# VectorE weights and sums five value pages of four samples; TensorE reads the sum

## What was changed

For samples 0 to 3, pages 0 to 4 of the sample are no longer read by TensorE. VectorE multiplies each in place by its weights (a value for each position and head, broadcast over 64 columns) and adds pages 1 to 4 to page 0: pages 0 and 1 in job 4b, 2 and 3 in job 4b + 1, page 4 in job 4b + 2. Eleven pages and the sum then make three quads: pages 5 to 8 in job 4b + 1, 9 to 12 in job 4b + 2, 13 to 15 and the sum in job 4b + 3; job 4b has none. The sum is read with a matrix of ones (and zeros). Pages are loaded in the order of their need, over eight slots, each page into the slot that is listed free earliest. Samples 4 to 7 keep four quads each, beside the heads.

```diff
+SUMMED, EARLY = 5, NS // 2
+VALUE_QUADS, QUAD_AT, SUM_AT, _need, _free = [], {}, {}, {}, {}
+for _b in range(NS):
+    _first = NPG * _b
+    _pages = list(range(_first, _first + NPG))
+    if _b < EARLY:
+        for _i, _at in enumerate((0, 0, 1, 1, 2)):
+            SUM_AT[_first + _i] = 4 * _b + _at
+            _need[_first + _i] = 4 * _b + _at + 0.1 * (_i + 1)
+            _free[_first + _i] = _need[_first + _i] + 0.2
+        _pages = _pages[SUMMED:] + [_first]
+    for _q in range(len(_pages) // QUAD):
+        _at = 4 * _b + _q + (1 if _b < EARLY else 0)
+        QUAD_AT[_at] = len(VALUE_QUADS)
+        VALUE_QUADS.append(tuple(_pages[QUAD * _q:QUAD * (_q + 1)]))
+        for _n in VALUE_QUADS[-1]:
+            _need.setdefault(_n, _at + 0.8)
+            _free[_n] = _at + 0.9
+QUAD_OF = {n: q for q, pages in enumerate(VALUE_QUADS) for n in pages}
+VALUE_ORDER = sorted(_need, key=lambda n: (_need[n], n))
+VALUE_PLACE = {n: i for i, n in enumerate(VALUE_ORDER)}
+_until = {s: -8 + i for i, s in enumerate(SLOT_OF[-8:]) if s != 7} | {8: -0.5}
+for _n in VALUE_ORDER:
+    _s = min(_until, key=lambda s: (_until[s], s))
+    _until[_s] = _free[_n]
+    SLOT_OF.append(_s)
...
-                    sp.wait_ge(S("v_used"), (before - NSB - NPAGES) // QUAD + 1)
+                    n = VALUE_ORDER[before - NSB - NPAGES]
+                    if n in QUAD_OF:
+                        sp.wait_ge(S("v_used"), QUAD_OF[n] + 1)
+                    else:
+                        sp.wait_ge(S("v_added"), sums_through(n))
...
+            def sum_values(job):
+
+                for n in (n for n in SUM_AT if SUM_AT[n] == job):
+                    b, j, e = n // NPG, n % NPG, NSB + NPAGES + VALUE_PLACE[n]
+                    c = (j * NS // 2 + b // 2) * ZC + b % 2 * 2 * SH
+                    at, total = slot[SLOT_OF[e]][:], slot[SLOT_OF[NSB + NPAGES + VALUE_PLACE[n - j]]][:]
+                    dve.wait_ge(S("zs_out"), 4)
+                    dve.wait_ge(S(f"slot_in{SLOT_OF[e]}"), 16 * SLOT_TURN[e])
+                    by_head = at.rearrange("p (h d) -> p h d", d=HD)
+                    own.then(nc.vector.tensor_tensor(by_head, by_head, zs[:, c:c + SH].unsqueeze(2).to_broadcast([P, SH, HD]),
+                                                     ALU.mult))
+                    if j:
+                        nc.vector.tensor_tensor(total, total, at, ALU.add).then_inc(S("v_added"), 1)
+                        dve.wait_ge(S("v_added"), sums_through(n))
...
             for i in range(24):
                 u = i % 8
                 j = PHASES["g1"][0] + i
                 if 8 <= i < 23:
                     split_lo(j + 1)
...
+                if i >= 8:
+                    sum_values(i - 8)
...
-            def value_quad(m0):
+            def value_quad(q):
+
+                pages = VALUE_QUADS[q]
+                b = pages[0] // NPG
+                summed = b < EARLY and pages[-1] % NPG == 0
...
+                if summed:
+                    pe.wait_ge(S("v_added"), sums_through(pages[-1] + SUMMED))
...
                 for t in range(2):
-                    for g in range(QUAD):
-                        c = ((j0 + g) * NS // 2 + b // 2) * ZC + b % 2 * SH
-                        last = nc.tensor.matmul(pp[3][32 * g:32 * g + 32, t, :], zs[:, c:c + 32],
-                                                slot[SLOT_OF[e0 + g]][:, t * 512:(t + 1) * 512],
-                                                start=(j0 == 0 and b % 2 == 0), stop=(j0 == NPG - QUAD and b % 2 == 1),
-                                                skip_group_check=True)
+                    for g, n in enumerate(pages):
+                        c = (n % NPG * NS // 2 + b // 2) * ZC + b % 2 * SH
+                        weights = onesum[:, b % 2 * SH:b % 2 * SH + SW] if summed and g == QUAD - 1 else zs[:, c:c + SW]
+                        last = nc.tensor.matmul(pp[3][32 * g:32 * g + 32, t, :], weights,
+                                                slot[SLOT_OF[NSB + NPAGES + VALUE_PLACE[n]]][:, t * 512:(t + 1) * 512],
+                                                start=first, stop=last_one, skip_group_check=True)
                 last.then_inc(S("v_used"), 1)
...
-                    value_quad(QUAD * (i - 8))
+                    if i - 8 in QUAD_AT:
+                        value_quad(QUAD_AT[i - 8])
```

More of the change, by code:

```diff
@@ L83 @@
 SLOT_OF += [n % 4 if n < FEW else (n - FEW) % 8 for n in range(NPAGES)]
[L84 to L87, removed]
+QUAD = 4
+SUMMED, EARLY = 5, NS // 2
[24 more added lines that the diff above has]
+    SLOT_OF.append(_s)
 SLOT_TURN, SLOT_LAST = [], []
@@ L92 @@
     SLOT_LAST.append(_before[-1] if _before else None)
-QUAD = 4
 PAIR_BUF, PAIR_TURN = {}, {}
@@ L189, in tiles_before, with quads_through, sums_through @@
     return max((tiles_through(i) for i in range(1, j) if set(banks_of(i)) & set(banks_of(j))), default=0)
-QUADS = NPAGES // QUAD
-PER_TWO = 2 * NPG // QUAD
+def quads_through(b):
+    return sum(pages[0] // NPG // 2 <= b for pages in VALUE_QUADS)
+def sums_through(n):
+    return sum(i % NPG and i <= n for i in SUM_AT)
 class Steps:
@@ L257, in build @@
         samT = new("samT", [P, NS, KT])
+        off_biasrow = top[0]
         biasrow = new("biasrow", [1, P])
+        onesum = at("onesum", [P, ZC], F32, off_biasrow)
         biasbc = new("biasbc", [P, SH])
@@ L510, in load_page @@
             def load_page(n):
-                idx = sp.value_load(ptab[0:1, n % NPAGES:n % NPAGES + 1], min_val=0, max_val=cache_k.shape[0] - 1)
+                page = n if n < NPAGES else VALUE_ORDER[n - NPAGES]
+                idx = sp.value_load(ptab[0:1, page:page + 1], min_val=0, max_val=cache_k.shape[0] - 1)
                 slot_free(NSB + n)
@@ L624, in _ @@
             pool.wait_ge(S("s_used"), S_WIDE)
-            nc.gpsimd.memset(attT[:], 0.0).then_inc(S("att_zero"), 1)
+            nc.gpsimd.memset(attT[:], 0.0).then_inc(S("masks"), 1)
             for j in range(PHASES["v"][0], PHASES["K"][0]):
@@ L629, in _ @@
             pool.wait_ge(S("a_t"), 4)
-            nc.gpsimd.memset(zs[:].rearrange("p (n k h) -> p n k h", k=3, h=SH)[:, :, 1], 0.0).then_inc(S("zs_pad"), 1)
+            own.did(nc.gpsimd.memset(onesum[:], 1.0))
+            own.wait()
+            own.then(nc.gpsimd.memset(onesum[:, SH:2 * SH], 0.0))
+            nc.gpsimd.memset(zs[:].rearrange("p (n k h) -> p n k h", k=3, h=SH)[:, :, 1], 0.0).then_inc(S("masks"), 1)
             for i in range(4):
@@ L1364, in _ @@
             attm = attmask[:].bitcast(I32).unsqueeze(1).to_broadcast([P, TB, P])
-            dve.wait_ge(S("att_zero"), 1)
+            dve.wait_ge(S("masks"), 2)
             for u in range(8):
@@ L1436, in _ @@
                 score_pages(j)
+            def sum_values(job):
[11 more added lines that the diff above has]
+                        dve.wait_ge(S("v_added"), sums_through(n))
             def sample_rows(b):
-                dve.wait_ge(S("v_used"), (b + 1) * PER_TWO)
+                dve.wait_ge(S("v_used"), quads_through(b))
                 nc.vector.tensor_tensor(ob[:].rearrange("p (h d) -> p h d", d=HD),
@@ L1466, in _ @@
                     split_lo(j + 1)
-                quad = i - 8
-                done = quad // PER_TWO - 1 if quad > 0 and quad % PER_TWO == 0 else None
+                done = 0 if i == 16 else None
+                if i >= 8:
+                    sum_values(i - 8)
                 if done is not None:
@@ L2067, in values @@
                 last.then_inc(S("o_p"), 1)
-            def value_quad(m0):
-                b, j0 = m0 // NPG, m0 % NPG
-                e0 = NSB + NPAGES + m0
-                for e in range(e0, e0 + QUAD):
+            def value_quad(q):
+                pages = VALUE_QUADS[q]
+                b = pages[0] // NPG
+                summed = b < EARLY and pages[-1] % NPG == 0
+                first, last_one = q == (quads_through(b // 2 - 1) if b >= 2 else 0), q == quads_through(b // 2) - 1
+                for n in pages:
+                    e = NSB + NPAGES + VALUE_PLACE[n]
                     pe.wait_ge(S(f"slot_in{SLOT_OF[e]}"), 16 * SLOT_TURN[e])
-                if j0 == 0 and b and b % 2 == 0:
+                if summed:
+                    pe.wait_ge(S("v_added"), sums_through(pages[-1] + SUMMED))
+                if first and b:
                     pe.wait_ge(S("so1_used"), b // 2)
                 for t in range(2):
-                    for g in range(QUAD):
-                        c = ((j0 + g) * NS // 2 + b // 2) * ZC + b % 2 * SH
-                        last = nc.tensor.matmul(pp[3][32 * g:32 * g + 32, t, :], zs[:, c:c + 32],
-                                                slot[SLOT_OF[e0 + g]][:, t * 512:(t + 1) * 512],
-                                                start=(j0 == 0 and b % 2 == 0), stop=(j0 == NPG - QUAD and b % 2 == 1),
-                                                skip_group_check=True)
+                    for g, n in enumerate(pages):
```

(12 more changed lines are left out.)

## The program it belongs to

```python
def one_block(args):
    qblk, pos = args
    z = jnp.einsum('bqhd,bkhd->bhqk', qblk, k).astype(jnp.float32) * scale + bias_f
    mask = k_pos[None, :] < pos[:, None]
    log_keep = jnp.where(mask, jax.nn.log_sigmoid(-z), 0.0)
    later = lax.cumsum(log_keep, axis=3, reverse=True) - log_keep
    a = jnp.where(mask, jnp.exp(jax.nn.log_sigmoid(z) + later), 0.0)
    return jnp.einsum('bhqk,bkhd->bqhd', a.astype(v.dtype), v)
...
k_past = cache_k[page_table].reshape(db, n_pages * PAGE_SIZE, SB_HEADS, SB_HD)
v_past = cache_v[page_table].reshape(db, n_pages * PAGE_SIZE, SB_HEADS, SB_HD)
```

## Baseline

| what | value |
|---|---|
| time, median of 3 runs | 893.49 us (893.46 to 893.99) |
| the profiled execution: its time, its span | 891.69 us, 890.0 us |
| PE, DVE, ACT, POOL busy, whole span | 95%, 62%, 51%, 31% |
| granted TensorE clock, 532 to 662 us | 1.00 |
| 532.0 to 548.5 us (two jobs, 16.5 us): PE, DVE busy | 16.50 us, 3.85 us |
| same stretch: DMA share, rate | 0.96, 336 GB/s |
| value matmuls L2080, whole span | x480, 61.5 us busy |

### Its profile

The page is one execution under the profiler, slowest core; times in us unless marked ns, Lnnn a source line. Parts: engine busy times, 40 slices in busy tenths (PEclk is TensorE's granted clock), DMA queues, the critical chain, the costliest instruction groups (busy, mean ns, idle before and its releaser), DMA issues.

```text
span 890.0 us, 14818 instructions
## 1 busy us (share of the span) xinstructions
PE 846.0 (95%) x5057; PEld 586.4 (66%) x5057; DVE 553.3 (62%) x678; ACT 456.5 (51%) x1529; POOL 277.9 (31%) x149
## 2 busy tenths in 40 slices
PE   5999999999999999999998999999989999999995
PEld 3666667767754444454487878778744444799995
DVE  4555475679856869989995632232267777555553
ACT  5611382236658677759772422212288766444433
POOL 3000000865776998994970000000100000021110
PEclk9999999999999999999999999999999999999997
DMA  9799868656599998988995069998898879221202
GB/s 332 273 372 399 314 228 286 215 156 216 187 311 368 377 329 306 333 330 312 344 385 189 1 234 327 357 342 305 306 331 296 320 272 362 101 95 49 95 1 96
DMA packets 109531, 232.52 MB, mean 261 GB/s; under 512 B 7473, under 2 KB 66680, under 8 KB 109456
## 3 DMA queue, kind: packets, MB, share of 16 engines
q1 hardware_dynamic: 50992, 172.16, 53.1%
q10 hardware_dynamic: 58464, 59.41, 20.0%
HBM read 220.41 MB, written 11.14 MB: 260 GB/s over the span
## 4 chain that ended last, share of the span: by engine, by line
PE 71%; DVE 8%; DMA 7%; ACT 6%; issue 4%; POOL 2%; SPq 1%; ACTq 0%; POOLq 0%; DVEq 0%
PE pp L1659 18%; PE pp L1646 15%; PE pp L1662 9%; PE pp L2080 6%; PE pp L2037 4%; DMA s<-in_state_gla_dram 3%; POOL slot L621 2%; PE pp L2064 2%; DMA slot<-in_cache_k_dram 2%; PE pp L1623 2%; PE pp L1643 2%; PE pp L2051 2%; PE pp L1674 2%; DMA slot<-in_cache_v_dram 1%; ACT slot L827 1%
## 5 line engine op out<-in xcount | busy, mean ns | idle before, releaser
L621 POOL TENSOR_TENSOR slot<-slot,qb 128x1024 f32<-128x1024 f32 x95 | 246.9, 2629 | 101.8 <-DMA slot<-in_cache_k_dram 62.9
L1307 DVE TENSOR_REDUCE zall<-slot 128x16 f32<-128x1024 f32 x99 | 119.1, 1215 | 21.7 <-POOL slot L621 20.6
L1122 DVE TENSOR_TENSOR w_lo<-w_raw,w_hi 128x1024 fp32r<-128x1024 f32 x57 | 80.0, 1405 | 68.0 <-ACT w_hi L671 67.8
L827 ACT ACTIVATE slot<-slot 128x64 f32<-128x64 f32 x464 | 111.0, 241 | 20.5 <-POOL slot L621 20.5
L671 ACT CAST w_hi<-w_raw 128x1024 fp32r<-128x1024 f32 x58 | 60.5, 1045 | 79.0 <-PE pp L1662 47.1
L827 ACT ACTIVATION_READ_ACCUMULATOR slot<-slot 128x1 f32 x464 | 87.1, 188 | 0.0
L1646 PE MATMUL pp<-xn,w_raw 128*128 128x512 f32 x192 | 84.3, 593 | 0.5 <-ACT xn L682 0.5
L1646 PE MATMUL pp<-xn,w_unsplit 128*128 128x512 f32 x192 | 83.9, 592 | 0.0
L1662 PE MATMUL pp<-xa_hi,w_hi 128*128 128x512 f32 x200 | 81.5, 407 | 1.9 <-DVE w_lo L1122 1.9
L1659 PE MATMUL pp<-xb_hi,w_hi 128*128 128x260 f32 x384 | 78.9, 287 | 1.1 <-DVE w_lo L1122 0.9
L1662 PE MATMUL pp<-xa_hi,w_lo 128*128 128x512 f32 x200 | 79.2, 396 | 0.0
(11 more groups left out here) (321 smaller groups left out, 1435.8 us busy)
## 6 DMA issues: line engine op xcount, KB each, us to landing
slot<-in_cache_k_dram SPq DMA_DIRECT2D x128, 512.0 KB, 5.9
slot<-in_cache_v_dram SPq DMA_DIRECT2D x120, 512.0 KB, 5.8
w_raw<-in_gla_w_in_dram ACTq DMA_DIRECT2D x12, 1024.0 KB, 8.7
slot<-in_gla_w_in_dram SPq DMA_DIRECT2D x24, 512.0 KB, 9.4
w_raw<-in_w_kv_dram ACTq DMA_DIRECT2D x8, 1024.0 KB, 10.9
w_raw<-in_w_ple_gate_dram ACTq DMA_DIRECT2D x6, 1024.0 KB, 5.3
s<-in_state_gla_dram SPq DMA_DIRECT2D x1, 4096.0 KB, 27.3
out_dram<-s ACTq DMA_DIRECT2D x4, 1024.0 KB, 10.1
```

The source lines that it names most:

```text
L621: nc.gpsimd.tensor_tensor(slot[s][:], slot[s][:], qb[:, (n // NPG) % 2, :], ALU.mult).then_inc(S("k_mul_pool"), 1)
L827: ins = nc.scalar.activation(part, part, ACT.Copy, accum_out=zall[:, n % NPG, b * SH + h:b * SH + h + 1])
L1122: nc.vector.tensor_tensor(lo, raw, hi.bitcast(F32), ALU.subtract).then_inc(S("w_split"), 1)
L1307: nc.vector.tensor_reduce(zall[:, n % NPG, b * SH:(b + 1) * SH], at.rearrange("p (h d) -> p h d", d=HD), AX.X, ALU.add).then_inc(S("k_used ...
```

## Measured

The kernel now needs 1.3% more time.

The changed kernel takes 905.47 us (median of four runs, 898.86 to 906.96) against 893.48 us (887.79 to 893.99) for the kernel before on the same chip: a ratio of 1.0133, with a 95% interval of 1.0099 to 1.0167. It is slower by 1.3%. The profiled execution is the longest of the four: it took 906.96 us, its span is 905.1 us, and the mean granted clock over it is 0.981, against 0.983 to 0.987 in the other three.

What follows compares the result with a forecast made beforehand. TensorE was taken to set the pace beside the second layer's keys and values. From 893.5 us, 7.6 us saved on quads and 8.4 us of new page waits gave +0.8 us: 894.3 us, range 888.5 to 898.5 us.

Steps and rivals of the forecast that it cites:

- What TensorE gets back: Beside the second layer's keys and values: four value quads fewer, one for each of samples 0 to 3, 7.6 us less.
- VectorE has room: Beside the second layer's keys and values: VectorE is busy 1.9 us per 8.2 us period; nine 1.22 us operations per sample fit.
- Late pages: Quad with pages 9 to 12: pages 10 to 12 get slots late, have 5 us, need 6 to 9; 8.4 us waits.
- The step that failed: TensorE's sum beside the second layer's keys and values: 8.4 us of new waits against 7.6 us saved, +0.8 us.
- The way out that I named: Page loads for samples 0 to 3: each lands in 3.6 us, waits shrink to about 1 us each, time 889.9 us.

## Looking back

### Why the prediction missed

It forecast 894.3 us, about no change, with a range up to 898.5 us; the kernel took 905.47 us, 12.0 us more than before. Slower had the largest chance (0.45), but the forecast time was no more than 0.8 us above the kernel before, and the size was missed.

The main cause of the measured outcome: four value quads less on TensorE (a quad is its matmuls on four pages of values) save 8.0 us, but TensorE now waits 10.5 us for pages whose slots VectorE frees late and 2.7 us for rows that VectorE takes behind its sums, and the matmuls behind these waits cost another 7.6 us at a lower granted clock.

**What TensorE gets back: right.** The prediction took 4 x 1.9 = 7.6 us for the four removed value quads; they are worth 8.0 us. The stage is what runs from the first product of the second layer's keys and values to the last quad beside them. With VectorE's operations cut to 16 columns the stage took 126.1 us and with pages of 64 columns 126.2 us, against 132.3 us before, in spite of 3.0 and 3.1 us of waits left in them: the quads and the small waits of before are worth about 9 us. With the operations cut, the kernel took 885.26 us in all, against 892.99 us for the kernel before on that chip.

**VectorE has room: right in amount.** The sums' operations took 1.22 us each, and no product after the first waited for a split or an evacuation. With the same operations spread over four jobs of a sample and not three, the stage took 134.9 and not 143.9 us and the kernel 896.48 us, so it wasn't their amount.

**Late pages: the mechanism right, the term somewhat small.** A page needed for the third job of a sample reuses a slot that VectorE frees with its last addition of the job before, and two more pages queue behind it. The prediction gave TensorE a wait of 2.1 us for each of four samples, 8.4 us in all. Measured: 3.95, 3.39, 0.60 and 2.54 us, 10.5 us. The prediction gave the three loads 5 us from the freed slot to the quad's need and took them to need 6 to 9 us. Measured, they had 3.8, 5.5, 6.9 and 5.9 us and needed 7.6, 8.8, 7.3 and 8.3. In the first sample VectorE started its four operations 5.3 us into the product and not 3.8, since the first job's sums and other work stood ahead of them on VectorE; it ended at 528.5 us, the product ahead of the quad ended at 532.3 us, and the third page landed at 536.1 us. With pages of 32 KB, which landed in 1.7 us, 0.4 us of page waits were left; with VectorE's operations cut to 16 columns, so that the slots came free early, 3.0 us.

**The step that failed: a wait was priced at its own length.** The sum was "8.4 us of new waits against 7.6 us saved". A product, a quad or a turn behind such a wait was taken at its length of before. But TensorE's granted clock was 0.55 and 0.50 in the quads behind the two longest page waits: these quads took 3.35 and 3.64 us instead of 1.88, products behind them and behind the wait for the rows 6.2 to 7.1 us instead of 5.75. That cost 7.6 us more, almost as much as the quads had brought, and about 6 us of it stand behind the page waits. This is read from the granted clock and the lengths in one execution; no run held the waits and took the lower clock away. The Trainium skill, "TensorE: Matmul & The Clock Gate", section "What's actually happening", says that the slow state is the default and that activity releases it; by that, a stage which hardly paused could not have shown it, and the trace agrees: 1.00 all through this stage before, where no pause was over 0.64 us, and the lower level only behind idle time after. With the measured page waits and the 6 us behind them the prediction's own sum gives 893.5 - 7.6 + 10.5 + 6 = 902.4 us, outside its range.

**Not seen at all: an order on VectorE.** Beside the ninth of the sixteen products VectorE takes the first two samples' rows out of PSUM behind three sum operations, and TensorE waits 2.7 us for them. With the rows taken first, and nothing else changed, the wait was gone, the stage took 137.2 instead of 143.9 us, and the kernel took 1.0061 times the time before in place of 1.0133. Of these 6.7 us, 4.2 are the wait and the slower matmuls right behind it; the rest isn't shown to come from the order. (Two chips, each against the kernel before on it.)

**In sum,** stage by stage: 123.1 us without any wait, 10.5 us for pages, 2.7 us for the rows, 7.6 us of slower matmuls: 143.9 us against 132.3 us before. Against the prediction's sum of +0.8 us the stage grew by 11.6: 7.6 us are the clock, 2.7 the rows, 2.1 the longer page waits, less 1.6 for quads and small waits that were worth 9.2 and not 7.6. The other 3.5 us between the two profiled spans lie outside the stage, 2.1 us of it ahead. The 1.4 us behind it are in the attention heads, in which the prediction let nothing change: the work there did stay, but one wait of 2.39 us, there before too, was now followed by the lower clock (0.71, before 1.00). The profiled execution is the longest of four; the medians differ by 12.0 us.

**The way out that I named** was each page landing 3.6 us after its issue, and then 889.9 us. In the changed kernel the first of the three pages of a sample landed in 3.4 to 5.5 us and the third in 5.0 to 5.9, each issued 1.1 to 2.0 us after the one before. In the sample whose pages landed in 3.4, 4.5 and 5.0 us the wait was 0.60 us, so the way out was there once in four. In the first sample they took 4.2, 4.3 and 5.0 us and the wait was the longest, 3.95 us, since there the slots came free later than the prediction had worked out.

### What to carry to other kernels

When work moves to an idle engine, its buffers move too: write down when each buffer becomes free under the new owner, and whose load stands behind it, before crediting the busy engine's saving. Price a wait of TensorE in a stage that ran without a gap at more than its length: of the twelve waits of 1.9 us and more that the changed kernel and its variants had in this stage, seven were followed by the lower clock, so give the next matmuls' cost at that clock a chance of its own. And look on the helping engine for the one short task, off the loop's usual pattern, that someone waits for, and put it first.

### What I had not expected of the hardware

The same wait of TensorE had different prices. Its wait for the rows was 2.66 to 2.69 us in three kernels. With narrow pages it was followed by a granted clock of 1.00 and a product of 5.73 us; with the sums spread by 0.50 and then 0.65, and a product of 7.59 us. Of the page waits, those of 3.39, 3.95 and 4.33 us were followed by the lower clock, but one of 3.50 us (sums spread over four jobs) was not, while one of 2.22 us (rows taken first) was. The plainest case lies outside the stage: in the second attention head TensorE waits 2.39 us for ScalarE in all six kernels. Before, with the sums spread and with the rows first the granted clock behind it was 1.00; after, with the operations cut and with narrow pages it was 0.71, 0.69 and 0.68, and the matmuls up to the head's quad took 5.3 to 5.4 us and not 3.7. So the length of a wait alone didn't decide it; what else did is left open, no experiment took it apart.

A page load's time to landing depends on what else is under way. In the kernel before, one page of 512 KB issued at about 534.6 us landed in 3.6 us, and one issued some 2 us later in 6.9 us; between them another page, an output of 256 KB and 1024 KB of weights had been issued, the last two on ScalarE's queue. Which of them cost how much isn't shown. The Trainium skill, "DMA: Bandwidth & Descriptors", section "Issuing engines are not separate DMA queues", says that loads issued by different engines run on the same 16 DMA engines and interleave; these two rows agree with it.
